# An encoder trunk on eight cores: gate and up projections by seven block products for eight

**Trace summary.** How to read it: one execution, slowest core, us unless ns; L and a number is a source line. 1 busy time by engine, 2 the same in 40 slices (tenths; PEclk the granted TensorE clock), 3 DMA queues, 4 the chain that set the end, 5 groups by cost and what they waited for, 6 DMA issues and landing times.

```text
span 5409.5 us, 86999 instructions; the slowest of 8 cores (5318.9 to 5409.5 us)
## 1 busy us (share of the span) xinstructions
PE 5178.6 (96%) x32321; PEld 3184.6 (59%) x32444; DVE 2542.9 (47%) x2812; ACT 1219.0 (23%) x1971; POOL 1427.7 (26%) x2513
## 2 busy tenths in 40 slices
PE   5899999899999999999999999998999999999998
PEld 4465656556565756565665656564666556565645
DVE  3543636254543636363635445352736353636332
ACT  2222222222222222222222222222222222222121
POOL 2322223132322223222323232222322222323121
PEclk9999999999999999999999999999999999999999
DMA  9889988977856574755768999899687565656363
GB/s 178 168 144 168 211 175 216 170 206 186 225 163 182 176 173 150 174 177 152 178 168 176 168 201 190 182 199 189 187 202 209 147 195 167 185 153 197 124 193 106
DMA packets 489166, 961.30 MB, mean 178 GB/s; under 512 B 249296, under 2 KB 250352, under 8 KB 488752
## 3 DMA queue, kind: packets, MB, share of 16 engines
q0 software_dynamic: 181152, 584.33, 46.8%
q1 hardware_dynamic: 289744, 307.42, 23.6%
q10 hardware_dynamic: 17856, 63.97, 3.2%
HBM read 947.72 MB, written 169.08 MB: 206 GB/s over the span
## 4 chain that ended last, share of the span: by engine, by line
PE 82%; DMA 11%; DVE 2%; issue 2%; POOL 2%; ACT 1%; SPq 0%; DVEq 0%; ACTq 0%; POOLq 0%
PE pair L288 65%; PE pair L318 12%; PE pair L364 4%; DMA f_t<-ht 2%; DMA slot<-w_bf 2%; DMA w_f<-slot 2%; DMA xs<-xin 1%; DVE om L511 1%; DMA xs<-x 1%; POOL rst L749 1%; DMA slot<-w_d 1%; ACT junk L393 1%; POOL ssq L747 1%; DMA hid<-w_pw 0%; DMA w_bf<-slot 0%
## 5 line engine op out<-in xcount | busy, mean ns | idle before, releaser
L288 PE MATMUL pair<-h_t,slot 128*128 128x384 f16 (+4 forms) x13824 | 2029.3, 310 | 21.1 <-DVE mix L514 8.6
L288 PE MATMUL pair<-f_t,slot 128*128 128x320 f16 (+2 forms) x12672 | 1850.1, 309 | 43.6 <-ACT tmp L464 31.2
L288 PEld LDWEIGHTS pair<-h_t,slot 128*128 128x128 f16 x13824 | 1355.0, 98 | 693.9 <-issue 27.4
L288 PEld LDWEIGHTS pair<-f_t,slot 128*128 128x128 f16 x12672 | 1242.5, 98 | 648.5 <-issue 45.4
L318 PE MATMUL pair<-slot,hid 128*128 128x512 bf16 (+1 forms) x4181 | 947.8, 385 | 83.7 <-DVE o L653 24.0
L514 DVE TENSOR_TENSOR hid<-pair,tmp 128x640 bf16<-128x640 f32 (+2 forms) x396 | 344.6, 870 | 1340.4 <-PE pair L288 1260.5
L318 PEld LDWEIGHTS pair<-slot,hid 128*128 128x128 bf16 x4268 | 419.2, 99 | 609.4 <-issue 130.7
L715 POOL DMA_DIRECT2D slot<-w_f x510 | 278.9, 547 | 1285.4 <-PE pair L288 1008.0
L464 ACT ACTIVATE tmp<-pair 128x640 f32<-128x640 f32 (+2 forms) x396 | 292.6, 740 | 1381.6 <-PE pair L288 1247.1
L445 ACT ACTIVATE mix<-pair 128x768 f32<-128x768 f32 (+4 forms) x288 | 214.3, 744 | 778.6 <-PE pair L288 778.6
L364 PE MATMUL pair<-slot,m_t 128*128 128x512 bf16 x1516 | 341.1, 385 | 16.5 <-POOL hist L826 6.3
(11 more groups left out here) (53 smaller groups left out, 2433.8 us busy)
## 6 DMA issues: line engine op xcount, KB each, us to landing
slot<-w_f POOLq DMA_DIRECT2D x510, 512.0 KB, 4.7
slot<-w_bf POOLq DMA_DIRECT2D x152, 512.0 KB, 4.6
slot<-w_gu POOLq DMA_DIRECT2D x150, 512.0 KB, 8.4
slot<-w_in POOLq DMA_DIRECT2D x104, 512.0 KB, 10.2
xmid<-om SPq DMA_DIRECT2D x96, 512.0 KB, 3.9
xr<-xmid SPq DMA_DIRECT2D x96, 512.0 KB, 10.0
w_f<-slot ACTq DMA_DIRECT2D x92, 512.0 KB, 7.0
slot<-w_d POOLq DMA_DIRECT2D x72, 512.0 KB, 11.0
```

The lines of the kernel that those rows point to most:

```text
L288: i = e.matmul(p[:, a * 512:a * 512 + hw], lhsT=w[:, k * 128:k * 128 + 128], rhs=rhs[:, k, a * hw:a * hw + hw], start=(k == 0), stop=(k == ...
```

**Old kernel.**

| what | value |
| --- | --- |
| median of 3 runs | 5410.44 us (5406.2 to 5411.13) |
| the profiled execution's own time | 5411.09 us |
| its span (slowest core, core 6) | 5409.5 us; the other cores 5318.9 to 5387.6 us |
| TensorE busy with products | 5178.6 us, 96% |
| VectorE, ScalarE, GpSimd busy | 2542.9 us (47%), 1219.0 us (23%), 1427.7 us (26%) |
| granted TensorE clock, mean of that core | 0.985 |
| chain that ended last, by engine | PE 82%, DMA 11%, DVE 2%, issue 2%, POOL 2%, ACT 1% |

**Task.**

```python
def encoder_layer(x, ...):                       # DEPTH = 2 layers, D_MODEL = 1024, FFN_HIDDEN = 2816
    h = rmsnorm(x, g_pre_mix)
    u = jnp.einsum('bsd,dc->bsc', h, w_in)       # 6144 columns
    ...                                          # pooling and short convolution, gated: m
    x = x + rmsnorm(jnp.einsum('bsd,de->bse', m, w_out), g_post_mix)
    f = rmsnorm(x, g_pre_ffn)
    hid = jax.nn.silu(jnp.einsum('bsd,df->bsf', f, w_ffn_gate)) * jnp.einsum('bsd,df->bsf', f, w_ffn_up)
    x = x + rmsnorm(jnp.einsum('bsf,fd->bsd', hid, w_ffn_down), g_post_ffn)
    return x
```

**Change tried.** The gate's and the up weights of 1024 rows are split in two halves of rows and two of column blocks (k and k + 11), the activations in two halves of rows and two of positions. Eleven steps take the place of 22; a step takes gate and up of two column blocks through seven block products p1 to p7 where eight would stand, each over four chunks and half the positions. Four sums of weight blocks (sums) and four of activations (t1 to t4) feed them. In a layer's first tiles GpSimd makes two of the weight sums and VectorE the other two; one tile stores them (w_sum), and later tiles load them. ScalarE copies three half-results of a step out of PSUM (s1, s2, s4), VectorE adds a PSUM pair to each (c11, c21, c22), and four half-width silu and multiplications end the step. The sums' buffers share memory with o0 and mix[1], t1 to t4 with mix[0], the stages with om and tmp. The next tiles' hist_in moves behind gate_up, and norm1 stands one step after its rstd. A unit of gate and up weights holds 1536 columns instead of 2048.

```diff
...
-    return 1024 if kind[0] == "d" and i == 5 else 2048
+    return 1536 if kind == "gu" else 1024 if kind[0] == "d" and i == 5 else 2048
...
+    w_sum = nc.dram_tensor("w_sum", [DEPTH, 2 * QC, 128, 2048], F16).ap()
...
+        sums = ([o0[:, :, :].rearrange("p a b -> p (a b)").bitcast(F16)[:, i * 2048:i * 2048 + 2048] for i in range(3)]
+                + [mix[1][:, :, :].rearrange("p a b -> p (a b)").bitcast(F16)[:, i * 2048:i * 2048 + 2048] for i in range(3)])
+        t_all = mix[0][:, :, :].rearrange("p a b -> p (a b)").bitcast(F16)[:, 0:16 * 384].rearrange("p (i k t) -> p i k t", i=4, k=4)
...
             def gate_up(n):
...
+                b11, b21, b22 = f_t[:, 0:4, 0:hw], f_t[:, 4:8, 0:hw], f_t[:, 4:8, hw:2 * hw]
+                t1, t2, t3, t4 = (t_all[:, i, :, 0:hw] for i in range(4))
+                def product(name, k, p, left, right, fresh):
+                    for x in range(2):
+                        for kk in range(4):
+                            i = e.matmul(p[:, x * 512:x * 512 + hw], lhsT=left(x)[:, kk * 128:kk * 128 + 128], rhs=right[:, kk, :],
+                                         start=(fresh and kk == 0), stop=(kk == 3), skip_group_check=True)
+                    i.then_inc(pe_done.sem, pe_done.tick((name, n, k)))
+                def raw(k, part):
+                    return lambda x: slot16(unit_no[("gu", n, 2 * k + x)] % NS)[:, part * 512:part * 512 + 512]
+                def summed(k, part):
+                    return lambda x: sums[(2 * k + x) % 6][:, part * 512:part * 512 + 512]
+                for k in range(QC + 1):
+                    if k < QC:
+                        for x in range(2):
+                            unit("gu", n, 2 * k + x)
+                        product("p1", k, take_pair(k % 3, ("h12", n, k)), raw(k, 0), b11, True)
+                    if k > 0:
+                        e.wait_ge(act_done.sem, act_done.at(("s4", n, k - 1)))
+                        product("p3", k - 1, pairs[(k - 1) % 3], summed(k - 1, 3), b22, False)
+                    if k < QC:
+                        product("p2", k, take_pair(3, ("c11", n, k)), raw(k, 1), b21, True)
+                        for x in range(2):
+                            q = 2 * k + x
+                            if from16(n, "gu", q):
+                                e.wait_ge(sum_loaded[q % 6].sem, sum_loaded[q % 6].at((n, q)))
+                            else:
+                                e.wait_ge(dve_done.sem, dve_done.at(("sum24", n, q)))
+                        if k == 0:
+                            e.wait_ge(dve_done.sem, dve_done.at(("t", n, 3)))
+                        e.wait_ge(act_done.sem, act_done.at(("s1", n, k)))
+                        product("p6", k, pairs[k % 3], summed(k, 1), t2, False)
+                    if k > 0:
+                        e.wait_ge(dve_done.sem, dve_done.at(("c22", n, k - 1)))
+                        product("p4", k - 1, pairs[(k - 2) % 3], raw(k - 1, 2), t4, False)
+                        for x in range(2):
+                            used("gu", n, 2 * (k - 1) + x)
+                    if k < QC:
+                        product("p7", k, take_pair((k - 1) % 3, ("c21", n, k)), summed(k, 2), t3, True)
+                        e.wait_ge(act_done.sem, act_done.at(("s2", n, k)))
+                        product("p5", k, pairs[k % 3], summed(k, 0), t1, False)
+                rotation[0] = 0
...
+            def keep_sums(n, q):
+                if keeps(n, "gu", q):
+                    e.wait_ge(dve_done.sem, dve_done.at(("sum24", n, q)))
+                    e.dma_start(out=w_sum[TILES[n].layer, q], in_=sums[q % 6]).then_inc(
+                        sum_stored[q % 6].sem, sum_stored[q % 6].tick((n, q), 16))
...
+                def snap(name, p, product, k, before):
+                    e.wait_ge(pe_done.sem, pe_done.at((product, n, k)))
+                    if k >= 2:
+                        e.wait_ge(dve_done.sem, dve_done.at((before, n, k - 2)))
+                    e.activation(out=stage(name, k, t.fw), in_=halves(pairs[p], t.fw), func=AF.Copy).then_inc(
+                        act_done.sem, act_done.tick((name, n, k)))
...
+                for k in range(QC + 1):
+                    if k < QC:
+                        snap("s1", k % 3, "p1", k, "h11")
+                    if k > 0:
+                        silu_staged("s4", "c22", k - 1, ("silu22", n, k - 1))
+                        e.wait_ge(pe_done.sem, pe_done.at(("p3", n, k - 1)))
+                        if k >= 3:
+                            e.wait_ge(dve_done.sem, dve_done.at(("h12", n, k - 3)))
+                        silu(stage12(k - 1, t.fw), pairs[(k - 1) % 3][:, 0:hw], ("silu12", n, k - 1))
+                    if k < QC:
+                        if k == 0 and n + 1 < N:
+                            e.wait_ge(pool_done.sem, pool_done.at(("m", n + 1, KC - 1)))
+                        snap("s2", k % 3, "p6", k, "h21")
+                        silu_staged("s1", "c11", k, ("silu11", n, k))
+                        if n + 2 < N and 2 <= k < 2 + count(n + 2, "h"):
+                            norm1_squares(n + 2, k - 2)
+                    if k > 0:
+                        silu_staged("s2", "c21", k - 1, ("silu21", n, k - 1))
+                    if k < QC:
+                        for x in range(2):
+                            keep_weights("gu", n, 2 * k + x)
+                            keep_sums(n, 2 * k + x)
+                        snap("s4", k % 3, "p5", k, "h22")
...
+                    if n >= 1 and c == KC - 1:
+                        right_sums(n - 1)
+                        for q in range(2):
+                            sums24(n - 1, q)
...
+                if n == N - 1:
+                    right_sums(n)
+                    for q in range(2):
+                        sums24(n, q)
+                def total(name, p, kept_sum, k, product):
+                    e.wait_ge(pe_done.sem, pe_done.at((product, n, k)))
+                    e.wait_ge(act_done.sem, act_done.at((kept_sum, n, k)))
+                    st = stage(kept_sum, k, t.fw)
+                    step(tt(st, halves(pairs[p], t.fw), st, ALU.add), (name, n, k))
...
+                for k in range(QC + 1):
+                    if k > 0:
+                        total("c22", (k - 2) % 3, "s4", k - 1, "p7")
+                        gated_staged("22", "s4", k - 1, QC + k - 1, hw)
+                        gated(("h12", n, k - 1), ("silu12", n, k - 1), stage12(k - 1, t.fw),
+                              pairs[(k - 1) % 3][:, 512:512 + hw], k - 1, hw)
+                    if k < QC:
+                        total("c11", 3, "s1", k, "p2")
+                        if k + 1 < QC:
+                            for x in range(2):
+                                sums24(n, 2 * (k + 1) + x)
+                        if n + 2 < N and 3 <= k < 3 + count(n + 2, "h"):
+                            norm1(n + 2, k - 3)
+                    if k > 0:
+                        total("c21", (k - 2) % 3, "s2", k - 1, "p4")
+                    if k < QC:
+                        gated_staged("11", "s1", k, k, 0)
+                    if k > 0:
+                        gated_staged("21", "s2", k - 1, QC + k - 1, 0)
+            def right_sums(n):
...
+                step(tt(t1, b12, b11, ALU.subtract), ("t", n, 0))
+                step(tt(t3, b22, b12, ALU.subtract), ("t", n, 2))
+                own(("t", n, 0))
+                step(tt(t2, b22, t1, ALU.subtract), ("t", n, 1))
+                own(("t", n, 1))
+                step(tt(t4, b21, t2, ALU.subtract), ("t", n, 3))
+            def sums24(n, q):
+                if from16(n, "gu", q):
+                    return
+                w, sl = slot16(unit_no[("gu", n, q)] % NS), sums[q % 6]
+                e.wait_ge(pool_done.sem, pool_done.at(("sum13", n, q)))
+                step(tt(sl[:, 512:1024], sl[:, 0:512], w[:, 0:512], ALU.subtract), ("sum2", n, q))
+                own(("sum2", n, q))
+                step(tt(sl[:, 1536:2048], w[:, 512:1024], sl[:, 512:1024], ALU.subtract), ("sum24", n, q))
...
+            def sums_of(n, q):
+                s = q % 6
...
+                if from16(n, "gu", q):
+                    e.dma_start(out=sums[s], in_=w_sum[TILES[n].layer, q]).then_inc(sum_loaded[s].sem, sum_loaded[s].tick((n, q), 16))
+                else:
+                    u = unit_no[("gu", n, q)]
+                    w = slot16(u % NS)
+                    e.wait_ge(slot_loaded[u % NS].sem, slot_loaded[u % NS].at(u))
+                    step(e.tensor_tensor(out=sums[s][:, 0:512], in0=w[:, 1536:2048], in1=w[:, 1024:1536], op=ALU.add), ("sum1", n, q))
+                    step(e.tensor_tensor(out=sums[s][:, 1024:1536], in0=w[:, 0:512], in1=w[:, 1536:2048], op=ALU.subtract),
+                         ("sum13", n, q))
...
+                    if n >= 1 and c == KC - 2:
+                        for q in range(3):
+                            sums_of(n - 1, q)
...
```

(117 more changed lines are left out.)

**Outcome.** Run time went up by 7.2%.

| | before | after |
| --- | --- | --- |
| median | 5410.78 us (5406.2 to 5427.13, 4 runs) | 5914.4 us (5817.66 to 6082.25, 4 runs) |
| ratio, with its 95% interval | 1 | 1.0718 [1.0632, 1.0804] |
| profiled execution, its span | 5411.09 us, 5409.5 us | 5817.66 us, 5816.1 us |
| core 6: span, granted clock | 5409.5 us, 0.985 | 5706.2 us, 0.956 |
| gate_up stages of core 6, 18 tiles | 1895 us | 2235 us |

The stage times are added up in the trace from a stage's first product to the next stage's first.

The account below looks back on a forecast made before the run. TensorE's products were taken to bound gate_up: 231 us saved, less 90 (seam), 18 (drain), 20 (transfers) and 50 (early tiles), left 53 us won, giving 5357 us, range 5265 to 5440.

Parts of the forecast that it names:

- The saving: gate_up, all 18 tiles: seven products for eight take away an eighth of 1850.1 us, 231 us.
- The early tiles: gate_up in 7 tiles' worth that make sums: GpSimd 5.4 us, VectorE 2.5 us, just full, some 50 us lost.
- The seam: Start of each gate_up: TensorE waits up to 7 us for t1 to t4; 5 us taken, 90 us in all.
- The steady step: Late gate_up step: VectorE needs about 5 us and ScalarE 4 us, which fits into 8.2 us.
- The transfers: gate_up: sums' loads add 11.5 MB, raw ones lose 2.9 MB; DMA share about 0.9, 20 us allowed.
- The drain of the last step: End of each tile's gate_up: last step drains through s4, p3 and p4, about 1 us a tile, 18 us.
- The way named as the strongest to be slower: Early tiles: GpSimd, slowed by VectorE's traffic, needs 10 to 11 us a step; with 7 us seam waits, about 5450 us.

Follow-up runs that it names:

- the stripped kernel: Changed kernel with no weight sums made, stored or loaded, no t1 to t4, norm blocks at every second step: 0.9843 of before, 5294.94 to 5328.01 us.

**Why the prediction was wrong.**

The main cause: the seven products need sums, and making and moving these cost more than the 231 us that the eighth product gave. The kernel went from 5410.78 us to 1.0718 times that, about 5800 us. With no weight sums made, stored or loaded, no sums of activations and the next tile's norm spread out, the same products, copies and additions took 5294.94 to 5328.01 us, 0.9843 [0.9794, 0.9891] of before: some 490 us came back. By parts, GpSimd's weight adds were worth about 140 us, the activations' sums 93, the transfers of the weight sums, with the rest already out, some 190. The norm, which is no part of the sums, was worth 48 to 97 us in a single execution. I had forecast 178 us of the 231 given back; measured, it was about 620, these 490 and some 130 that stay open.

The saving. The sum began with 231 us, an eighth of the products. That was right: they were busy for 1850.1 us before and for 1651.8 us in the stripped kernel, against 1619 by the sum.

The early tiles. I called GpSimd and VectorE just full there, with some 50 us lost. This step failed most plainly. It added up each engine's work by itself, and that was not far off: GpSimd's add took 1.16 us where I had reckoned 1.35, VectorE's 0.42 us where I had reckoned 0.62. But the two engines don't run side by side here. A VectorE operation with both inputs in SBUF stood still for a whole run of GpSimd's adds, 4.39 us for one that takes 0.5; one with an input in PSUM never did (559 ns at most). That was 268 us of VectorE's time, 26 before, while VectorE waited only 9.7 us for GpSimd to finish a sum. With all sums made on VectorE, more work for the fuller engine, the kernel took 1.0465 [1.0434, 1.0495] of before, some 140 us less than with the sums shared out; with no weight sums made at all it took 1.0509 [1.0373, 1.0645], no gain beyond that. The Trainium skill, SBUF — State Buffer (Who interferes with whom), states that a VectorE instruction with two SBUF inputs contends with a GpSimd instruction that reads SBUF; the trace agrees, with that 559 against 5071 ns.

The seam. I had TensorE wait up to 7 us per tile for t1 to t4 and took 5, 90 us in all. The mechanism was right, the term was mis-sized: 153 us over 17 tiles, and 24.7 us in the last, where the first copy waited for stores to free om. Behind such a wait 24 products ran partly at 1.2 GHz and took 5.94 us in place of 3.44. In the 11 tiles that don't start with the making of weight sums the wait was 6.9 us on average. That this is the bound of 7 is partly luck, since two errors cancel. The four adds took 5.0 us, not 7: one of 1280 elements took 0.82 to 0.89 us when nothing hindered it, half of what I had bounded it by, but GpSimd's own add of the mixer's branches held the first ones up (3.16 us for two). And in the first step p6 stands behind two products, 2.34 us, not three. The Trainium skill, VectorE: DVE Perf Modes (perf-mode tier table), has tensor_tensor on 16-bit data at twice the rate; the trace agrees, with 0.82 us for 1280 16-bit elements as for 640 of float32. In six early tiles the wait was 7.5 to 14.8 us, because the weight sums of two units stand ahead of p6 as well; the forecast had left them out. Without t1 to t4 the kernel took 1.0546 [1.0521, 1.0571] of before, 93 us less than with them.

The steady step. I had VectorE's 5 us and ScalarE's 4 us of work fit into a step of 8.2. They do, and it is beside the point. ScalarE works in order: it stood at the next norm's squares until their rows had landed, 7 to 13 us in several tiles and 174 us in all of gate_up, and the copy s4 stood behind it, 151.9 us of TensorE's time. The rows are asked for when a buffer is free, after the block two before has been scaled, less than a step ahead of their squares. With a norm block at every second step the waits fell to 34.0 us and the kernel took 5730.0 us in a single execution, against 5777.75 and 5827.09. My sum had no term for it.

The transfers. I had put the DMA share (the busy share of the core's DMA engines) at about 0.9 with the sums' loads and allowed 20 us. This is the term that missed by most. The share was near enough in late tiles (0.76 at 100 us a stage, 0.83 at 90 us), and there the loads cost 1.7 us. The term failed in the tiles that still convert and store weights: the stores and loads of the sums came on top. With the other three parts out, leaving the transfers out as well took the kernel from 5493.78 and 5508.27 us to 5294.94 to 5328.01, some 190 us; 100 us of that are the gate_up of the third and fourth tile of each layer. How much they cost beside the other waits was not tried.

The drain of the last step, 18 us in the forecast, came as forecast: 1.0 to 1.1 us per tile before the last p3, 18.7 us in the trace.

The way named as the strongest to be slower had GpSimd slowed by VectorE's traffic to 10 to 11 us a step, with waits of 7 us at the seams, and gave 5450 us. It named the right pair of engines with the slowed one the wrong way round: GpSimd was busy for 64 us in the 11 steps of the first tile, 5.8 us a step. And its 5450 us held neither the transfers nor the norm.

What stays open: of the 5294.94 to 5328.01 us, 115 to 148 lie above 5410.78 - 231. In gate_up TensorE still waits 140 us there (core 7): 39.3 us for the first step's s2, which waits until GpSimd's last add of the mixer has read tmp, 31.7 us in three waits for VectorE, 22 us for loads of weights, some 20 us in the last tile for om, and the drains. No run isolated these.

**What to carry to other kernels.**

Before a tensor engine at 96% is relieved by giving work to the others, look at whether those others can run at the same time on the same memory: shares of 62% for VectorE and 34% for GpSimd, over the changed kernel, look like room and are none where one halts the other. A dependency per step makes every wait of an in-order queue a wait of the engine that bounds; ask of each wait in each queue what stands behind it. Reckon the transfers of extra operands in the stages where the transfers are already full, not on the average.

**What the runs showed of the hardware.**

A VectorE operation with two SBUF inputs is held not for one GpSimd instruction but for a whole run of them: 4.39 us over four adds of 1.15 us, and 7.9 us for an add of 0.42 over six of GpSimd's adds in a row. TensorE's granted clock fell to its lower level, 1.2 GHz, in a wait of 6.92 us, and the 24 products behind it took 5.94 us in place of 3.44.
